# An expert-choice encoder layer: GpSimd's gathers of expert rows, in another order against its additions

**Trace summary.** The page is one execution under the profiler, slowest core; times in us unless marked ns, Lnnn a source line. Parts: engine busy times, 40 slices in busy tenths (PEclk is TensorE's granted clock), DMA queues, the critical chain, the costliest instruction groups (busy, mean ns, idle before and its releaser), DMA issues.

```text
span 2532.7 us, 39773 instructions
## 1 busy us (share of the span) xinstructions
PE 2452.8 (97%) x15840; PEld 1599.1 (63%) x15840; DVE 1520.1 (60%) x2295; ACT 500.7 (20%) x973; POOL 696.2 (27%) x579
## 2 busy tenths in 40 slices
PE   7999999999999999999999999989999999999997
PEld 3555666677777777777776444656566666666566
DVE  2566776522355354363546448784877887787765
ACT  2334776200111100011101111211111111111113
POOL 1334444000000000000023002113645665565553
PEclk8999999999999999999999999999999999999999
DMA  7003112210111011110102063368888888888885
GB/s 278 25 17 113 51 35 84 68 50 25 30 39 40 25 34 34 34 50 25 42 17 63 25 214 136 103 217 277 270 297 267 275 275 293 272 276 272 278 276 205
DMA packets 233266, 342.39 MB, mean 135 GB/s; under 512 B 9664, under 2 KB 111328, under 8 KB 233168
## 3 DMA queue, kind: packets, MB, share of 16 engines
q1 hardware_dynamic: 222240, 318.54, 37.0%
q0 software_dynamic: 10928, 22.50, 4.0%
HBM read 312.92 MB, written 28.08 MB: 135 GB/s over the span
## 4 chain that ended last, share of the span: by engine, by line
PE 65%; POOL 15%; issue 14%; ACT 2%; DVE 2%; DMA 1%; SPq 1%; POOLq 0%; DVEq 0%; ACTq 0%
PE PS L2408 36%; PE PS L2312 7%; POOL RQ L975 6%; PE PS L2507 5%; PE PS L2403 4%; POOL carried L817 4%; PE PS L2629 2%; POOL RT L833 2%; PE PS L2354 2%; ACT RT L1078 2%; PE PS L2281 1%; POOL RV L969 1%; PE PS L2647 1%; POOL y_rows L982 1%; PE PS L2675 1%
## 5 line engine op out<-in xcount | busy, mean ns | idle before, releaser
L817 POOL TENSOR_TENSOR carried<-half 128x1 f32<-128x1 f32 x182 | 155.6, 855 | 515.8 <-DVE RQ L2063 178.7
L2408 PE MATMUL PS<-R,RW 128*128 128x320 f32 x928 | 255.9, 432 | 0.0
L2408 PE MATMUL PS<-RQ,RT 128*128 128x320 f32 x912 | 250.2, 432 | 0.0
L889 POOL MEMSET RC<- 128x1312 f32 x1 | 1.2, 1191 | 836.9 <-DVE RV L1586 836.9
L2675 PE MATMUL PS<-R,RY 128*64 128x256 f32 x2016 | 229.7, 379 | 0.9 <-DVE RC L2011 0.9
L2408 PEld LDWEIGHTS PS<-R,RW 128*128 128x128 f32 x928 | 175.9, 190 | 72.8 <-issue 0.2
L2408 PEld LDWEIGHTS PS<-RQ,RT 128*128 128x128 f32 x912 | 172.9, 190 | 71.6 <-issue 0.2
L2675 PEld LDWEIGHTS PS<-R,RY 128*64 128x64 f32 x2016 | 144.8, 137 | 73.9 <-DVE RC L2011 1.3
L2312 PE MATMUL PS<-R,RW 128*128 128x512 f32 (+1 forms) x480 | 177.5, 527 | 0.4 <-DMA R<-in_w_in_dram 0.4
L975 POOL DMA_INDIRECT RQ<-h_rows,RV x75 | 166.3, 2217 | 20.5 <-issue 18.4
L1586 DVE TENSOR_TENSOR RQ<-RQ,PS 128x640 f32<-128x640 f32 (+1 forms) x66 | 52.9, 801 | 180.1 <-PE PS L2408 165.7
(11 more groups left out here) (419 smaller groups left out, 4231.0 us busy)
## 6 DMA issues: line engine op xcount, KB each, us to landing
R<-in_e_w_dram SPq DMA_DIRECT2D x112, 1024.0 KB, 7.5
RT<-in_e_w_dram SPq DMA_DIRECT2D x45, 1024.0 KB, 6.5
RW<-in_w_in_dram SPq DMA_DIRECT2D x39, 512.0 KB, 4.0
R<-in_e_w_dram SPq DMA_DIRECT2D x9, 2048.0 KB, 13.6
R<-in_w_ada_dram SPq DMA_DIRECT2D x16, 1024.0 KB, 5.2
RW<-in_e_w_dram SPq DMA_DIRECT2D x15, 1024.0 KB, 8.8
RT<-in_p_all_dram SPq DMA_DIRECT2D x30, 256.0 KB, 3.3
RT<-in_w_in_dram SPq DMA_DIRECT2D x13, 512.0 KB, 5.4
```

What stands on the lines that cost most here:

```text
L817: own.did(pool.tensor_tensor(carried[:, at:at + 1], half[:, 0:1], half[:, 1:2], ALU.add))
L2408: last = pe.matmul(dst[:, h, :], a[:, k, :], b[:, k, HN * h:HN * h + HN], start=k == 0, stop=k == depth - 1)
```

**Timings so far.**

- time of the profiled execution: 2534.51 us
- its span in the trace: 2532.7 us
- TensorE busy: 2452.8 us (97%), granted clock 0.991 of full
- VectorE busy: 1520.1 us (60%)
- ScalarE busy: 500.7 us (20%)
- GpSimd busy: 696.2 us (27%)
- loop body of the experts, from one sample addition to the next: 2053.02 to 2103.17, 50.15 us
- share of the DMA engines, 2047 to 2052, 2052 to 2057 and 2057 to 2062 us: 1.01, 0.30, 0.89

**Reference program.**

```python
def _expert_choice(h, r_w, r_b, w1, w3, w2):
    ...
    cap = EC_CAPACITY * n_tok // N_EXPERTS          # 128 rows of the prompt, 32 of the sample
    ...
    gate, idx = lax.top_k(aff.T, cap)
    xg = hf[idx]
    a = jnp.einsum('ecd,edf->ecf', xg, w1)
    b = jnp.einsum('ecd,edf->ecf', xg, w3)
    out = jnp.einsum('ecf,efd->ecd', jax.nn.silu(a) * b, w2) * gate[..., None].astype(h.dtype)
    y = jnp.zeros_like(hf).at[idx.reshape(-1)].add(out.reshape(-1, D))
    return y.reshape(B, T, D)
```

**Patch.** GpSimd issues the gather for expert 2 ahead of expert 0's additions and that for expert 3 ahead of expert 1's; in its loop, now from 2 to 13, it issues the gather for e + 2 ahead of e's additions. Expert 14's additions stand alone behind the loop. The buffer, the semaphores and the work of all other engines are as they were; each gather still waits until VectorE has turned the rows in the buffer.

```diff
             gather(1, xg_s_turned_and_w1_used, 1)
+            gather(2, xgT_p_copied, 2)
             add_rows(0, y_quarters, add_idx_s, idx_q, out_s, out_s_ready, 1, out_s_added)
             add_rows(0, y_rows, add_idx_p, idx_p, out_p, out_p_ready, 1, out_p_added)
             n = own.n
-            gather(2, xgT_p_copied, 2)
+            gather(3, xgT_p_copied, 3)
             scatter(1)
             per = own.n - n
-            with pool.Fori(2, NE - 1) as e:
+            with pool.Fori(2, NE - 2) as e:
                 own.enter(e - 2, per)
-                gather(e + 1, xgT_p_copied, e + 1)
+                gather(e + 2, xgT_p_copied, e + 2)
                 scatter(e)
-                own.leave(NE - 3)
+                own.leave(NE - 4)
+            scatter(NE - 2)
```

**Estimate beforehand.** TensorE was taken to bound the experts' loop, its only listed wait there being for VectorE's product C21. 14 iterations times 1.31 us is 18.3 us; 2532.4 less 18.3 is 2514.1 us, range 2508 to 2525.

**After the run.** The kernel now needs 0.85% less time.

| | before | after |
|---|---|---|
| time, median | 2531.75 us (4 runs) | 2511.52 us (4 runs, 2509.73 to 2512.01) |
| time of the profiled execution | 2534.51 us | 2509.73 us |
| its span | 2532.7 us | 2507.9 us |

The ratio is 0.9915, 95% interval 0.9898 to 0.9932: 20.2 us less, faster by 0.8%.

A forecast was written before the change was run, and what follows sets the result against it.

The forecast's parts named there:

- The cause: Experts' loop: VectorE waits 2.06 us for the gather's DMA before its turn and C21; TensorE then waits 1.31 us.
- The size: TensorE's wait at the G21 transposes goes, 1.31 us in each of 14 iterations, 18.3 us in all.
- Additions that come up to 5 us later: GpSimd's moved gather, 19.3 us, sends the three additions out by about 2073 instead of 2069, without reaching TensorE.
- The way in which it could have ended slower: Gather's DMA makes last weight quarters 2 us late in 14 iterations: 28 us lost, 2542 us; slower, chance 0.04.

**Why the prediction was right.**

**The cause: right, and the main one.** TensorE's wait for VectorE's product C21 is what the change removed: 19.6 us in fourteen bodies before, none after. The prediction said that VectorE waited some 2 us in every iteration for the gathered rows before it could turn them, that the product C21 stood behind this turn, and that TensorE waited for C21. With GpSimd's order left as it was and only the turn moved behind the product C12, the kernel took 2512.45 us, as with the change (2511.52 us); with both edits 2510.23 us. The gain is that wait and what the clock lost behind it: the loop body falls from 50.08 us (the mean of twelve of thirteen intervals; the thirteenth stands below) to 48.59 us in all three. With the last piece of each gather issued 3.6 us later than before the change, TensorE's wait grew by 3.65 us an iteration.

**The size: close, by a term slightly too small.** It forecast 14 times 1.31 us, 18.3 us; measured are 20.2 us, and 22.5 us against thirteen other runs of the kernel before. The term is short in two ways. It was the mean of eleven bodies and left out the first, whose wait was 2.63 us. And it came from the idle entries of TensorE, where an idle entry holds less than the whole of a stall. Start to start, before the change, from the transposes of G11 to the sample's product:

```profile
2042.74 0.60 PE L2681 MATMUL PS<-ident,RC 128*128 128x128 f32 x4
2044.56 0.44 PE L2681 MATMUL PS<-ident,RC 128*128 128x128 f32 x2 [1.22 <-DVE RC L2017]
2044.93 3.66 PE L2636 MATMUL PS<-R,RQ 128*32 128x256 f32 x64
```

That is 2.19 us; after the change it is 0.74 us (2033.30 to 2034.04). The stall is worth 1.45 us where the entry says 1.22 us. Over the twelve ordinary intervals the body gained 1.49 us (50.08 to 48.59 us in the mean).

**Left out: the clock behind a long wait.** The loop did not repeat itself quite: in two of the fourteen bodies of the profiled execution before, the wait was longer and the product behind it slower. TensorE in those bodies:

```profile
1792.58 0.69 PE L2681 MATMUL PS<-ident,RC 128*128 128x128 f32 x2 [2.63 <-DVE RC L2017]
1793.20 4.76 PE L2636 MATMUL PS<-R,RQ 128*32 128x256 f32 x64
...
2395.43 0.44 PE L2681 MATMUL PS<-ident,RC 128*128 128x128 f32 x2 [1.75 <-DVE RC L2017]
2395.80 5.35 PE L2636 MATMUL PS<-R,RQ 128*32 128x256 f32 x64
```

and the stretch of 5 us in the second, where the granted clock, third from the end of the row, is 0.66 of full:

```profile
2395.00:2400.00 5.00, 4.57 (x50) 2.47 (x54) 2.22 (x7) 0.38 (x1) 0.00 (x0) 0.66 1.04 386
```

The spans of the two profiled executions differ by 24.8 us, and the parts add up to it, taken between VectorE's sample outputs: the first body gave 4.15 us (42.34 to 38.19 us), twelve bodies 17.9 us, the one with the 1.75 us wait 3.65 us (52.24 to 48.59 us); 0.95 us were lost ahead of the experts, where the change touches nothing. The profiled execution before, with this second dip, took 2534.51 us, 2.8 us over the median; whether the other executions had such a dip isn't known. With the last piece of each gather 3.6 us late a longer wait and such a product stand in all fourteen bodies: beside 51 us of longer waits the products took 24 us more than at full clock. In the first body the gather stood behind expert 0's additions; with only that gather left behind them the kernel took 2516.22 us, and the wait there was 2.20 us. The order alone does not set its length: with one more copy at the head of each gather, behind the same additions, GpSimd's small instructions there took 0.2 to 1.3 us instead of up to 4.8 us, and the first body had no wait.

**Additions that come up to 5 us later: did not happen.** The prediction priced the moved gather at its old 19.3 us. In the new place it took 7.2 us, and VectorE starts only one of its 2048-element sums of 2.28 us in that time, near its end (2039.26); the median gather issue fell from 2.23 to 0.96 us. The sample's addition goes out 3.42 us behind its output (2038.87 to 2042.29), for 3.27 us before, and the last of the prompt's 6.0 us behind its output in both (2061.24 to 2067.28, 2050.36 to 2056.40). The step did no harm, because it was a bound, and the bound was not reached.

**The way in which it could have ended slower: did not occur.** The prediction gave a small chance to weight loads that the gather's DMA makes late. The gather's packets do meet them (the DMA engines' share is 0.94 and 1.04 from 2031 to 2041), and the additions, now closer to them, land in 8.4 us for 5.4 us in the median. VectorE waited 2.3 and 2.4 us for weights ahead of the first body, before and after the change, and for none behind it; the loads' own median landing even fell, from 7.5 to 5.9 us. That is not the gain: with only the turn moved they landed in 7.4 us, with both edits in 7.3 us, and the kernel was as fast.

**What to carry to other kernels.**

Look for the instruction that waits ahead of the one the critical engine waits for: an in-order engine that stands at a late DMA holds back work that doesn't need it, and either an earlier issue or a later place for that wait removes the same time. Take the worth of a stall from the spacing of starts with and without it rather than from the idle entry, and add what the clock costs behind the longest ones. When an issue moves on GpSimd, price it by what VectorE runs in the new place, not by what it took in the old.

**What the runs showed of the hardware.**

GpSimd's small instructions keep step with VectorE's long sums of two SBUF inputs: in the loop bodies a 128x1 operation beside them took up to 2.33 us (in the first body up to 4.8 us) and a gather issue 1.9 to 2.9 us, away from them 0.18 to 0.2 us and 0.95 us. One more copy at the head of each gather vanished in this (2531.78 us for 2534.06 us), five copies where the sums end made the kernel 80 us slower. The Trainium skill, "SBUF — State Buffer", section "SBUF: two separate sides", has VectorE and GpSimd take a shared pair of ports in turn, each for a whole instruction, where VectorE's has two inputs in SBUF and GpSimd's reads SBUF. Durations that end with VectorE's agree (a copy of 2069.96 to 2072.21 beside a sum of 2069.89 to 2072.17); the lock itself no trace here shows.

TensorE's clock fell behind some waits of under 3 us and not behind others. Waits of 1.03 to 1.61 us at the G21 transposes (25 in two kernels) were followed by a sample product of 3.66 us at a granted clock of 1.00; waits of 1.75, 2.20 and 2.63 us, and all fourteen of 4.64 us and more, by one of 4.73 to 6.29 us. The granted clock in 5 us about the end of such a wait was between 0.50 and 0.77 of full, so that part of that time, and from 2188 to 2193 us of the kernel with the late piece (0.50) all of it, was at the lower of its two levels, 1.2 GHz. No wait fell between 1.61 and 1.75 us, and only the waits of 4.64 us and more were made by an edit. Behind the longest waits, 5.05 us in the mean, this cost another 1.7 us each in the sample's product.
